# Gate rows of the delta rule broadcast by TensorE and ScalarE instead of through DRAM, with the event orders of the second mixer set anew

### Which function is being tuned?

```python
def gated_delta_rule(q, k, v, g, beta):          # 8 heads, DK 128, DV 256
    q, k, v, beta = to_chunks(...)
    g = jnp.cumsum(to_chunks(g), axis=-1)
    decay = jnp.exp(jnp.where(incl, g[..., :, None] - g[..., None, :], -jnp.inf))
    kb = k * beta[..., None]
    lower = jnp.where(strict, jnp.einsum('nbhid,nbhjd->nbhij', kb, k) * decay, 0.0)
    sol = lax.linalg.triangular_solve(eye + lower, rhs, left_side=True, lower=True)
    ...
    q_dec = q * jnp.exp(g)[..., None]
    k_dec = k * jnp.exp(g[..., -1:] - g)[..., None]
    ...                                            # a scan over the chunks, state S

def hybrid_mixer(hn, ...):
    proj = hn @ w_in
    (dq, dk, dv, dz, da, db, sq, sk, sv, gate_dn, gate_sb) = jnp.split(proj, ...)
    q, k, v = ...                                  # conv, silu, l2norm of q and k
    g = -jnp.exp(a_log) * jax.nn.softplus(da + dt_bias)
    beta = jax.nn.sigmoid(db)
    o_dn = rmsnorm_2(gated_delta_rule(q, k, v, g, beta), dn_gain) * jax.nn.silu(dz)
    o_sb = stick_breaking_attention(rmsnorm_2(sq), rmsnorm_2(sk), sv)
    merged = sigmoid(gate_dn) * (o_dn @ w_branch_dn) + sigmoid(gate_sb) * (o_sb @ w_branch_sb)
    return merged @ w_out
```

### What does the change do?

The DRAM tensor `g_spill`, its write and the sixteen broadcasting reads are gone. In their place each head has four matmuls on TensorE (8 rows by 264 columns, the stationary operand a column of the identity broadcast to 128 columns, one per half of `gB` and of `r[3]`), each into a PSUM bank of the ring, and four ScalarE copies from PSUM to `gB` and `r[3]`. The event `bcast` is now given a weight of 1.8 in the order's arithmetic (0 before) and stands at other positions. The position tables of the delta rule (per head, first heads, last head) and of the attention are set anew: which events there are is the same, where they stand among the projection products is not.

```diff
--- before.py
+++ after.py
@@ -61,39 +61,38 @@
 
 
 
-PREPARE = ((1.5, "pair"), (6, "turn"), (9, "x1"), (13, "u1"), (18, "x2"), (23, "u2"),
+PREPARE = ((1, "pair"), (6, "turn"), (9, "x1"), (13, "u1"), (18, "x2"), (23, "u2"),
            (28, "x3"), (33, "u3"), (38, "x4"), (43, "u4"), (48, "x5"), (53, "u5"),
            (59, "x6"), (65, "u6"))
-DECAYS = ((66, "bcast"), (73, "decay"))
+DECAYS = ((72, "bcast"), (72.5, "decay"))
 SCAN = ((0.52, "v0"), (5.18, "s0"), (8.86, "k1"), (11.5, "v1"), (15.15, "s1"), (18.33, "k2"),
         (22.47, "v2"), (27.63, "s2"), (30.3, "k3"), (33.44, "v3"), (37.1, "s3"), (38.28, "k4"),
-        (46.41, "v4"), (52.07, "s4"), (53.4, "nsq"), (56.65, "norm"), (68.5, "gain0"), (69.6, "gain1"),
+        (46.41, "v4"), (48.07, "s4"), (53.4, "nsq"), (56.65, "norm"), (68.5, "gain0"), (69.6, "gain1"),
         (70.5, "parts"), (74.5, "hiz"))
-LAST_SCAN = ((0, "v0"), (6.02, "s0"), (6.52, "k1"), (6.52, "v1"), (6.71, "s1"), (10.88, "k2"),
-             (13.58, "v2"), (17.99, "s2"), (21.23, "k3"), (22.82, "v3"), (23.7, "s3"), (29.7, "k4"),
-             (33.71, "v4"), (36.84, "s4"), (40.32, "nsq"), (42.43, "norm"), (50.14, "gain0"), (50.86, "gain1"),
-             (51.45, "parts"), (51.97, "hiz"))
+LAST_SCAN = ((0, "v0"), (6.52, "s0"), (6.52, "k1"), (6.52, "v1"), (6.71, "s1"), (10.88, "k2"),
+             (13.58, "v2"), (17.99, "s2"), (19.73, "k3"), (22.82, "v3"), (23.7, "s3"), (23.7, "k4"),
+             (28.71, "v4"), (30.84, "s4"), (34.32, "nsq"), (36.43, "norm"), (44.14, "gain0"), (44.86, "gain1"),
+             (45.45, "parts"), (45.97, "hiz"))
 
 L2NORM = ((19.5, "siluqk"), (21, "siluz"), (23, "l2q"), (23, "lnq"), (27, "stq0"), (27, "stq1"),
-          (27, "stq2"), (39, "l2k"), (42, "lnk"), (48, "stk0"), (48, "stk1"), (48, "stk2"),
+          (27, "stq2"), (42, "l2k"), (42, "lnk"), (48, "stk0"), (48, "stk1"), (48, "stk2"),
           (48, "siluv"))
 L2_FIRST = ((21.01, "siluz"), (22.55, "siluqk"), (25.3, "l2q"), (25.3, "lnq"), (27.1, "stq0"), (30.4, "stq1"),
-            (30.4, "stq2"), (37, "l2k"), (40, "lnk"), (45.3, "stk0"), (45.9, "stk1"), (50, "stk2"),
-            (59.1, "siluv"))
-L2_LAST = ((18.91, "siluz"), (21.38, "siluqk"), (22.99, "l2q"), (22.99, "lnq"), (25.08, "stq0"), (26.13, "stq1"),
+            (30.4, "stq2"), (37, "l2k"), (37, "lnk"), (40.3, "stk0"), (41.4, "stk1"), (42.5, "stk2"),
+            (54.6, "siluv"))
+L2_LAST = ((18.91, "siluz"), (20.38, "siluqk"), (22.99, "l2q"), (22.99, "lnq"), (25.08, "stq0"), (26.13, "stq1"),
            (27.17, "stq2"), (30.21, "l2k"), (30.21, "lnk"), (30.21, "stk0"), (33.44, "stk1"), (34.48, "stk2"),
-           (42.3, "siluv"))
-
-FIRST_HEAD = ((9.9, "siluqk"), (13.95, "l2q"), (14.04, "lnq"), (18, "stq0"), (18.45, "stq1"), (18.45, "stq2"),
-              (19.34, "l2k"), (19.43, "lnk"), (22.85, "stk0"), (23.75, "stk1"), (24.65, "stk2"), (25.55, "siluv"))
-SECOND_HEAD = ((46.2, "siluqk"), (48.4, "l2q"), (48.4, "lnq"), (56.9, "stq0"), (58, "stq1"), (58.7, "stq2"),
-               (65.7, "l2k"), (65.81, "lnk"), (70.1, "stk0"), (71.8, "stk1"), (81.4, "stk2"), (81.4, "siluv"))
-FIRST_STEPS = ((4.95, "gates"), (13.2, "columns"))
-FIRST_PREPARE = ((14.85, "bcast"), (25.47, "decay"), (29.7, "pair"), (30.96, "turn"), (33.93, "x1"), (42.9, "u1"),
-                 (42.9, "x2"), (43.34, "u2"), (46.8, "x3"), (50.76, "u3"), (54.23, "x4"), (57.69, "u4"),
-                 (59.36, "x5"), (62.33, "u5"), (65.3, "x6"), (68.27, "u6"))
-FIRST_DECAYS = ((62.6, "bcast1"), (72.15, "decay1"))
-WORK = {"bcast": 0, "pair": 2.3, "turn": 0.6, "x": 1.4, "u": 1.9, "k": 0.5, "v": 0.5, "s": 1.4, "nsq": 0, "norm": 1.8,
+           (41.8, "siluv"))
+
+FIRST_HEAD = ((11, "siluqk"), (15.5, "l2q"), (15.6, "lnq"), (20, "stq0"), (20.5, "stq1"), (21.5, "stq2"),
+              (22.6, "l2k"), (22.7, "lnk"), (26.5, "stk0"), (27.5, "stk1"), (28.5, "stk2"), (29.5, "siluv"))
+SECOND_HEAD = ((46.2, "siluqk"), (48.4, "l2q"), (48.51, "lnq"), (52.9, "stq0"), (54, "stq1"), (54.7, "stq2"),
+               (61.7, "l2k"), (61.81, "lnk"), (66.1, "stk0"), (67.8, "stk1"), (74.4, "stk2"), (74.4, "siluv"))
+FIRST_STEPS = ((9.85, "gates"), (18.4, "columns"))
+FIRST_PREPARE = ((14.7, "bcast"), (28.3, "decay"), (33, "pair"), (34.4, "turn"), (37.7, "x1"), (41, "u1"),
+                 (44.3, "x2"), (48.15, "u2"), (52, "x3"), (56.4, "u3"), (60.25, "x4"), (64.1, "u4"),
+                 (65.95, "x5"), (69.25, "u5"), (72.55, "x6"), (75.85, "u6"), (75.85, "bcast1"), (75.85, "decay1"))
+WORK = {"bcast": 1.8, "pair": 2.3, "turn": 0.6, "x": 1.4, "u": 1.9, "k": 0.5, "v": 0.5, "s": 1.4, "nsq": 0, "norm": 1.8,
         "l2q": 0.9, "l2k": 0.9, "columns": 0.6}
 
 
@@ -158,7 +157,7 @@
     first = products("w_proj", [7 - 5 + j for j in range(3)] + [7 + j for j in range(4)] + [5, 6])
     steps = [(at, s, 0) for at, s in FIRST_STEPS]
     steps += [(at, s, -2) for at, s in FIRST_HEAD] + [(at, s, -1) for at, s in SECOND_HEAD]
-    steps += [(at, s.rstrip("1") if s[0] in "bd" else s, int(s in ("bcast1", "decay1"))) for at, s in FIRST_PREPARE + FIRST_DECAYS]
+    steps += [(at, s.rstrip("1") if s[0] in "bd" else s, int(s in ("bcast1", "decay1"))) for at, s in FIRST_PREPARE]
     out = products("w_proj", [1]) + timed(steps, first)
     for i in range(NH + 1):
         steps = []
@@ -193,22 +192,14 @@
     return out
 
 
-WEIGHTS = ((0, "w4"), (0.55, "x4"), (1, "y4"), (1.5, "w3"), (2.05, "x3"), (2.5, "y3"),
-           (3, "w2"), (3.55, "x2"), (5, "y2"), (5, "w1"), (5.05, "x1"), (5.5, "y1"),
-           (6, "w0"), (6.55, "x0"), (7, "y0"), (14, "pv"), (18, "oc"))
-SCORES = ((0.55, "z0"), (0.66, "l0"), (1.93, "p0"), (2.2, "z1"), (2.31, "l1"), (4.58, "p1"),
-          (4.58, "z2"), (4.58, "l2"), (9.62, "p2"), (9.9, "z3"), (10.01, "l3"), (11.28, "p3"),
-          (13.55, "z4"), (13.55, "l4"), (13.55, "p4"), (13.55, "vt"))
-BRANCHES = ((0.5, "b0"), (1.5, "b1"), (4, "b2"), (5, "b3"), (6, "b4"), (7.5, "b5"),
-            (8.5, "b6"), (10, "b7"))
-FIRST_NORMS = ((3, "qsq"), (3, "nq"), (6, "ksq"), (7, "nk"))
-SECOND_NORMS = ((13, "qsq"), (18, "nq"), (25, "ksq"), (30.5, "nk"))
-LAST_BRANCHES = ((6.3, "b0"), (9.9, "b1"), (10.8, "b2"), (11.7, "b3"), (11.7, "b4"), (19.5, "b5"),
-                 (19.5, "b6"), (20.4, "b7"))
-THIRD_NORMS = ((9.4, "qsq"), (11.5, "nq"), (17.77, "ksq"), (19.86, "nk"))
-FIRST_SCORES = ((14.3, "z0"), (16.02, "l0"), (18.55, "p0"), (19.1, "z1"), (19.32, "l1"), (21.85, "p1"),
-                (22.4, "z2"), (22.62, "l2"), (27.15, "p2"), (27.7, "z3"), (27.92, "l3"), (30.45, "p3"),
-                (32.45, "z4"), (32.45, "l4"), (32.45, "p4"), (32.45, "vt"))
+WEIGHTS = ((0, "w4"), (0.55, "x4"), (1, "y4"), (1.5, "w3"), (2.05, "x3"), (2.5, "y3"), (3, "w2"), (3.55, "x2"), (4, "y2"), (4.5, "w1"), (5.05, "x1"), (5.5, "y1"), (6, "w0"), (6.55, "x0"), (7, "y0"), (14, "pv"), (18, "oc"))
+SCORES = ((0.5, "z0"), (0.6, "l0"), (1.75, "p0"), (2, "z1"), (2.1, "l1"), (3.25, "p1"), (3.5, "z2"), (3.6, "l2"), (4.75, "p2"), (5, "z3"), (5.1, "l3"), (6.25, "p3"), (6.5, "z4"), (6.6, "l4"), (7.75, "p4"), (8, "vt"))
+BRANCHES = ((0.5, "b0"), (1.5, "b1"), (2.5, "b2"), (3.5, "b3"), (4.5, "b4"), (5.5, "b5"), (6.5, "b6"), (7.5, "b7"))
+FIRST_NORMS = ((0, "qsq"), (1, "nq"), (4, "ksq"), (5, "nk"))
+SECOND_NORMS = ((14, "qsq"), (16, "nq"), (20, "ksq"), (22, "nk"))
+LAST_BRANCHES = ((8.5, "b0"), (9.5, "b1"), (10.5, "b2"), (11.5, "b3"), (12.5, "b4"), (13.5, "b5"), (14.5, "b6"), (15.5, "b7"))
+THIRD_NORMS = ((9, "qsq"), (11, "nq"), (17, "ksq"), (19, "nk"))
+FIRST_SCORES = ((13, "z0"), (13.2, "l0"), (15.5, "p0"), (16, "z1"), (16.2, "l1"), (18.5, "p1"), (19, "z2"), (19.2, "l2"), (21.5, "p2"), (22, "z3"), (22.2, "l3"), (24.5, "p3"), (25, "z4"), (25.2, "l4"), (27.5, "p4"), (28, "vt"))
 NORMS = ((9, "qsq"), (11, "nq"), (17, "ksq"), (19, "nk"))
 
 
@@ -518,8 +509,8 @@
         self.l2_sq, self.l2_mm, self.l2_ln, self.l2_v, self.l2_exp, self.l2 = (
             new("l2_sq"), new("l2_mm"), new("l2_ln"), new("l2_v"), new("l2_exp"), new("l2"))
 
-        self.g_out, self.p_gb, self.p_dt, self.p_exp, self.p_incl, self.p_gl, self.p_lt = (
-            new("g_out"), new("p_gb"), new("p_dt"), new("p_exp"), new("p_incl"), new("p_gl"), new("p_lt"))
+        self.p_bc, self.p_gb, self.p_dt, self.p_exp, self.p_incl, self.p_gl, self.p_lt = (
+            new("p_bc"), new("p_gb"), new("p_dt"), new("p_exp"), new("p_incl"), new("p_gl"), new("p_lt"))
         self.p_pair, self.p_u, self.p_turn, self.p_ut, self.p_level = (
             new("p_pair"), new("p_u"), new("p_turn"), new("p_ut"), new("p_level"))
         self.p_x, self.p_xc, self.p_um, self.p_us = new("p_x"), new("p_xc"), new("p_um"), new("p_us")
@@ -912,6 +903,9 @@
         name, h = ev
         if name == "columns":
             chain.use(ev, s.gate_col, 6)
+        elif name == "bcast":
+            for i in range(4):
+                chain.use((name, h, i), s.p_gb, 4 * h + i + 1)
         elif name == "pair":
             for i, v in enumerate((1, 4, 5, 8)):
                 chain.use((name, h, i), s.p_u, 8 * h + v)
```

(32 more changed lines are left out.)

### Where does the old version spend its time?

One profiled execution on the slowest core, in us unless ns is written; L12 is line 12 of the kernel. 1 busy time (PEld: TensorE's weight loads), 2 busy tenths in 40 slices (PEclk: granted clock), 3 DMA queues, 4 the chain that ended last, 5 costly groups with the idle time before them and its releaser, 6 DMA issues.

```text
span 2948.6 us, 37147 instructions
## 1 busy us (share of the span) xinstructions
PE 2835.9 (96%) x14525; PEld 2258.6 (77%) x14525; DVE 1458.6 (49%) x2043; ACT 1136.4 (39%) x1691; POOL 516.0 (18%) x299
## 2 busy tenths in 40 slices
PE   7999999988999999999899999998989999999999
PEld 3888888846555588887798888887767776788887
DVE  5633434354445733335755555554356664753443
ACT  3311212223444332223555555453465564432221
POOL 0000000013110100001343443353332222200000
PEclk8999999999999999999899999999999999999999
DMA  5422223142011433333221211111211111323232
GB/s 216 141 78 86 83 75 92 52 146 91 29 36 58 171 100 93 93 99 109 63 58 44 64 59 51 51 55 39 65 64 51 58 58 54 136 93 96 90 100 79
DMA packets 69728, 241.78 MB, mean 82 GB/s; under 512 B 8074, under 2 KB 8202, under 8 KB 69170
## 3 DMA queue, kind: packets, MB, share of 16 engines
q1 hardware_dynamic: 61888, 221.28, 23.3%
q10 hardware_dynamic: 7666, 18.13, 1.8%
HBM read 232.74 MB, written 6.64 MB: 81 GB/s over the span
## 4 chain that ended last, share of the span: by engine, by line
PE 87%; ACT 7%; DVE 4%; DMA 1%; issue 1%; POOL 0%; ACTq 0%; DVEq 0%; SPq 0%; POOLq 0%
PE ps L1047 60%; PE ps L1077 3%; PE ps L1426 2%; PE ps L1228 2%; PE ps L1520 2%; PE ps L1197 2%; PE ps L1323 2%; PE ps L1363 2%; PE ps L1215 1%; PE ps L1250 1%; ACT w_hi L441 1%; PE ps L1355 1%; PE ps L1497 1%; ACT r L441 1%; PE ps L1206 1%
## 5 line engine op out<-in xcount | busy, mean ns | idle before, releaser
L1047 PE MATMUL ps<-Nh,w_hi 128*128 128x512 f32 (+1 forms) x1808 | 660.9, 366 | 18.5 <-DVE Nl L448 6.2
L1047 PE MATMUL ps<-Nl,w_hi 128*128 128x512 f32 (+1 forms) x1808 | 632.7, 350 | 0.0
L1047 PE MATMUL ps<-Nh,w_lo 128*128 128x512 f32 (+1 forms) x1808 | 630.5, 349 | 0.0
L441 ACT ACTIVATE w_hi<-w_raw 128x1024 fp32r<-128x1024 f32 (+1 forms) x352 | 368.2, 1046 | 614.5 <-PE ps L1047 533.0
L448 POOL TENSOR_TENSOR w_lo<-w_raw,w_hi 128x1024 fp32r<-128x1024 f32 x127 | 310.7, 2446 | 802.9 <-ACT w_hi L441 798.9
L448 DVE TENSOR_TENSOR w_lo<-w_raw,w_hi 128x1024 fp32r<-128x1024 f32 (+1 forms) x225 | 276.3, 1228 | 280.6 <-ACT w_hi L441 271.3
L1047 PEld LDWEIGHTS ps<-Nh,w_hi 128*128 128x128 f32 x1808 | 344.8, 191 | 86.3 <-issue 37.4
L1047 PEld LDWEIGHTS ps<-Nl,w_hi 128*128 128x128 f32 x1808 | 345.3, 191 | 49.2 <-issue 4.3
L1047 PEld LDWEIGHTS ps<-Nh,w_lo 128*128 128x128 f32 x1808 | 345.2, 191 | 44.0
L1047 PE MATMUL ps<-x1h,w_hi 128*128 128x512 f32 (+1 forms) x784 | 274.8, 350 | 9.7 <-ACT x1h L441 6.1
L1047 PE MATMUL ps<-x1l,w_hi 128*128 128x512 f32 (+1 forms) x784 | 268.0, 342 | 0.0
(11 more groups left out here) (336 smaller groups left out, 4800.8 us busy)
## 6 DMA issues: line engine op xcount, KB each, us to landing
w_raw<-in_w_in SPq DMA_DIRECT2D x132, 512.0 KB, 3.5
w_raw<-in_w_proj SPq DMA_DIRECT2D x89, 512.0 KB, 3.5
w_raw<-in_w_ada SPq DMA_DIRECT2D x44, 512.0 KB, 3.5
w_raw<-in_w_out SPq DMA_DIRECT2D x48, 448.0 KB, 3.3
w_raw<-in_w_out SPq DMA_DIRECT2D x24, 512.0 KB, 3.5
w_raw<-in_w_mix_in SPq DMA_DIRECT2D x19, 512.0 KB, 3.5
w_late<-in_w_ada SPq DMA_DIRECT2D x4, 2048.0 KB, 16.5
w_raw<-in_w_bdn SPq DMA_DIRECT2D x16, 512.0 KB, 3.5
```

Of the source, the lines that this page charges most:

```text
L441: self.then_inc(self.e.activation(out, in_, func, **kw), sem)
L1047: ins = e.matmul(out[:, 512 * j:512 * j + n], a[:, kk, :], x[:, kk, c0:c0 + n], start=k == 0 and p == 0, stop=k == nt - 1 and p == 2)
```

### How fast was the old version?

| | |
|---|---|
| median of 3 runs | 2947.95 us (2947.59 to 2950.46) |
| profiled execution | 2950.46 us, span 2948.6 us |
| TensorE (PE) busy | 2835.9 us, 96% of the span |
| VectorE (DVE) busy | 1458.6 us, 49% |
| ScalarE (ACT) busy | 1136.4 us, 39% |
| GpSimd (POOL) busy | 516.0 us, 18% |
| chain that ended last | PE 87%, ACT 7%, DVE 4%, DMA 1% |
| mean granted TensorE clock | 0.982 of full |

### What was predicted before the run?

TensorE was taken to bound the kernel. Matmuls 14, ScalarE's copies 3 and attention tables 4, less 2 for the first head, gave 19 us more: 2967 us expected, range 2954 to 2985, slower by over 0.2% at 0.86.

### Did it help?

Run time went up by 1.4%.

The changed kernel takes 2987.83 us (median of 4 runs, 2983.97 to 2989.41) against 2947.77 us (the kernel before, with a fourth run beside the three of the table): ratio 1.0138, with a 95% interval of 1.0117 to 1.0158. It is slower by about 40 us; 2967 us was forecast, 2985 us was the upper end of the range. The profiled execution of the changed kernel took 2990.59 us.

A forecast was written before the change was run, and what follows sets the result against it.

The forecast's parts named there:

- The added matmuls: TensorE, each head: four fp32 matmuls of 264 columns, 32 at 0.391 us, 12.5 us, perhaps 14 with weight loads and shape switches.
- ScalarE's copies: 32 copies of roughly 0.4 us ahead of decay work and the next head's first V copy: 3 us more.
- The first head: No more waiting for the round trip through DRAM; of 8 us TensorE idle in 1400 to 1450, 2 us given back.
- The delta-rule tables: Delta-rule heads: the sum held no term for their new positions; pair products' 15.3 us wait was named only beside ScalarE's copies.
- The attention tables: Attention heads: almost no slack to win, only the even spacing of score steps to lose from; 3 to 6 us slower.
- The way to the other side: Four added banks turn the ring, freeing pair products from the V copy: 27 us removed against 14 added, about 2935 us.

### Why the change made the kernel slower, and by twice what was forecast

The direction was right, and its reason as well (TensorE is full, work is added to it, the DMA it replaces was free); the size was wrong. **The main cause is the order of the work, not the broadcast.** Of about 40 us, the broadcast put alone into the kernel before costs about 11 (ratio 1.0038, 7 to 15 us), and the attention's position tables alone cost 14 to 17 (ratio 1.0049; 16.8 us in the trace). The rest of the delta-rule stretch, 24.2 - 10.9 = 13 us, belongs to the delta-rule tables together with the broadcast. This last part is a difference, not a run by itself. (The delta-rule stretch runs from ScalarE's copy of the gate rows out of PSUM, called the gates' copy, to the last product of the delta-rule heads; the attention stretch follows it. A boundary is the place between two heads.) With the changed delta-rule tables and the broadcast still by DMA the kernel took 20 us more, but its first decay came 6 us later than in the changed kernel, so that run can't size the part either. Step by step:

**The added matmuls, put at 12.5 to 14 us: too high.** The forecast multiplied 32 matmuls by 391 ns, the mean record of an fp32 matmul of 264 columns, and added something for weight loads. A matmul stands in the trace as two records that overlap, so this mean is neither the time of a matmul nor what it adds. What it adds is the slot up to the start of what follows. Two normalisation matmuls have one of 0.70 us, so 0.35 us each; four new ones have one of 1.09 us at the shortest, so 0.27 us each, with their weight loads inside it:

```profile
1571.88 1.05 PE L1413 MATMUL ps<-r,const 128*128 128x264 f32 x4
1572.58 0.59 PE L1047 MATMUL ps<-Nh,w_hi 128*128 128x512 f32 x1
```

The records of the eight broadcasts cover 9.4 us. That contracting over 8 rows instead of 128 saves nothing was assumed. It is so for a single record, 381 ns against 386 at the median. The slot per matmul is shorter all the same; whether the 8 rows or the longer group make it so wasn't tried. The Trainium skill's page "TensorE: Matmul & The Clock Gate", section "Why this matters for your kernels", states of 32 rows that a single matmul takes the time of one over 128. The records here agree (381 and 386 ns).

**ScalarE's copies, put at 3 us more of waiting at the pair products: not there by themselves.** With the broadcast alone that wait was 16.5 us against 15.3. In the new order they do count, about 2 us at one boundary, as told below.

**The first head, put at 2 us back: it lost 4.8.** The trip through DRAM was hidden. In the kernel before, the read of the gate row was issued at 1440.62 us, such a read lands after 3.4 us, and the first decay started at 1447.96, behind other work of ScalarE with no idle time ahead of it.

```profile
1440.62 0.35 ACTq L1885 DMA_DIRECT2D gB<-g_spill  x1
...
1446.51 1.33 ACT L441 ACTIVATE r<-r 128x528 f32<-128x528 f32 x2
1447.96 2.05 ACT L441 ACTIVATE DT<-gB,gcol 128x128 f32<-128x128 f32 x5
```

The 8 us in which TensorE idled there were read as a wait for the DMA. They were a wait of 6.0 us for `qk` of ScalarE, which ended ahead of the gates' copy, and one of 1.9 us for its `r`. With the broadcast alone, ScalarE has 1.75 us of copies more at this place and idles 2.19 us behind them, and the first decay comes 31.4 us after the gates' copy instead of 28.1. The slots of the two broadcasts in this part are about 2.4 of the 4.8 us.

**The delta-rule tables, put at nothing: about 13 us.** This step failed. The forecast named the wait of the pair products for the V copy, 15.3 us, and still counted only copies on it. It became 30.3 us. The four pair products of a head follow the step `v0`, and the last of them needs the PSUM bank that `v0` used, the steps' ring having four; so it waits until ScalarE has copied V out. Two moves make most of the growth. In each of four steady heads the pair products now follow `v0` directly, with one projection product fewer to run while ScalarE gets to V: the wait is 2.51 us a head, 1.77 before. And at the first boundary, in front of the third head's pair products, 8.87 us stand against 3.42 us for VectorE and 0.66 us for V before. The rest is 2.1 us at the second head's pair products and 1.7 us at the last head's. ScalarE at the first boundary, in the kernel before and then in the changed one (start, us, what, idle before):

```profile
1579.49 0.60 ACT L441 ACTIVATE zz<-ps 128x512 f32<-128x512 f32 x1 [2.73 <-DVE O L448]
...
1591.00 0.38 ACT L441 ACTIVATE V<-ps 128x256 f32<-128x256 f32 x1
```

```profile
1589.72 0.60 ACT L432 ACTIVATE zz<-ps 128x512 f32<-128x512 f32 x1 [5.41 <-DVE O L439]
1590.41 1.06 ACT L432 ACTIVATE w_hi<-w_raw 128x1024 fp32r<-128x1024 f32 x1
1591.58 0.88 ACT L432 ACTIVATE gB<-ps 128x264 f32<-128x264 f32 x2
1592.55 0.88 ACT L432 ACTIVATE r<-ps 128x264 f32<-128x264 f32 x2
1593.54 2.05 ACT L432 ACTIVATE DT<-gB,gcol 128x128 f32<-128x128 f32 x5
...
1603.20 0.39 ACT L432 ACTIVATE V<-ps 128x256 f32<-128x256 f32 x1
```

ScalarE idles 5.41 us instead of 2.73 for VectorE's gate product, which has the key's normalisation in front of it now. From `zz` to V it then takes 13.5 us instead of 11.5, as the four copies stand in between. These 2.7 and 2.0 us are nearly the whole growth of the wait at this boundary, from 4.1 to 8.9 us. The gate rows' matmuls ended at 1589.42, and their copies started only at 1591.58, behind `zz` and a weight split. The Trainium skill states in "PSUM — Partial Sum Buffer", section "Engine vs sequencer instructions", that the queues of ScalarE, VectorE and GpSimd are strictly first in, first out; the trace agrees, with these 2.2 us.

Each of the two terms can be taken away. With only the first head's normalisation put back in the changed kernel, ScalarE idles 2.72 us there and the wait is 5.8 us. With broadcast, decay and pair products put back to their old places, the copies fall into ScalarE's idle time, `zz` to V takes 11.5 us again, and the wait is 7.1 us; all such waits for V together fall from 30.3 to 20.8 us, and the delta-rule stretch by 7.2 us. Of the 13 us, 7.3 lie in the head that ends at this boundary (84.4 us, and 77.1 with the broadcast alone); beside the wait the granted clock is lower there, 0.95 against 0.98. The other entries of the delta-rule tables weren't tried one by one.

**The attention tables, put at 3 to 6 us: 14 to 17.** This step failed as much. The reasoning, no slack to win and some to lose, was right, but the loss was taken for small since the steps looked merely evened out. A steady attention head went from 38.3 to 39.9 us. In the kernel before, a weight split stood just ahead of the normalisation's square (`sr<-sbf`), and the copy of v's transpose (`vt`) came 7 us behind it:

```profile
2282.95 1.06 ACT L441 ACTIVATE w_hi<-w_raw 128x1024 fp32r<-128x1024 f32 x1
2284.04 0.64 ACT L441 ACTIVATE sr<-sbf 128x512 f32<-128x512 f32 x1
...
2291.34 0.96 ACT L441 ACTIVATE vt<-ps 128x512 f32<-128x512 f32 x2
```

All score steps and the transpose of v now end just ahead of the square, and ScalarE reaches it late:

```profile
2315.15 1.06 ACT L432 ACTIVATE w_hi<-w_raw 128x1024 fp32r<-128x1024 f32 x1
2316.31 0.96 ACT L432 ACTIVATE vt<-ps 128x512 f32<-128x512 f32 x2
2317.38 1.06 ACT L432 ACTIVATE w_hi<-w_raw 128x1024 fp32r<-128x1024 f32 x1
2318.47 0.63 ACT L432 ACTIVATE sr<-sbf 128x512 f32<-128x512 f32 x1
```

TensorE waited for that square 15.9 us over the heads, 3.6 before. With the table of score steps alone put back in the changed kernel, a head took 38.8 us and the wait fell to 10.0 us. Larger single waits remain at the first heads (2.5 and 4.3 us in the changed kernel) and the last branches (1.6 and 2.2 us); which entry makes each wasn't tried. All waits of TensorE in the attention stretch grew by 9.8 us, from 14.2 to 24.0, so they are not the whole of the 16.4; the granted clock fell there from 0.99 to 0.98 as well.

The way to the other side that the forecast named, the pair products no longer behind the V copy through a turn of the bank ring, did not occur. The ring of the steps has four banks and the broadcast takes four, so the banks that follow are the same as before.

### What carries over to other kernels?

When a diff retimes every static position, cost the positions, not only the instruction that was replaced: for each wait that already ends on a queue, list what now stands ahead of it in that queue, and multiply a wait of 1 us by the number of heads. A stretch in which the bound engine is 99% busy has little to win by such a move and much to lose: the attention stretch, 59.47 of 60 us busy in its middle, lost 16.4 us here, more than the added matmuls cover (9.4 us). Take an added matmul's price from the start of what follows its group, not from the mean of overlapping records. And before a difference of a few us between two traces is explained, look for a pair of traces that should not differ there and see by how much they do.

### What did the runs show of the hardware that was not expected?

TensorE's granted clock repaid the added work in the steady heads. Before, each of three successive heads has one episode of a little over 3 us at half clock (1.2 instead of 2.4 GHz), right behind its last pair product, with TensorE busy all through it:

```profile
1678.00:1681.00 3.00, 3.00 (x14) 2.82 (x13) 1.85 (x5) 0.00 (x0) 2.83 (x2) 0.50 0.42 156
1763.50:1766.50 3.00, 3.00 (x14) 2.82 (x14) 1.79 (x5) 0.00 (x0) 2.83 (x2) 0.50 0.43 150
```

With the broadcast alone, the same heads have none, though TensorE's wait for V ahead of each is 1.77 us in both kernels. What one episode costs is seen inside the changed kernel, in two heads with the same work:

```profile
1692.63:1779.10 86.47, 83.45 (x561) 73.01 (x561) 51.64 (x71) 47.41 (x79) 37.47 (x24) 1.00 0.15 50
1779.10:1867.14 88.04, 85.02 (x561) 74.51 (x562) 51.64 (x71) 47.41 (x79) 37.48 (x24) 0.98 0.15 48
```

The instructions and the waits are equal; the second takes 1.57 us more at a clock of 0.98. Whether a head has such an episode therefore shifts comparisons between traces by more than a head's share of the broadcast, 1.2 us. Why it came in one case and not in the other stays open. Ahead of the changed part too, the profiled executions differ: the gates' copy started between 1411.8 and 1419.9 us in kernels with the same instructions up to there, which is why the stretches above are counted from it.
